# New pairing of the projection stages in a hybrid block on eight cores: keys with queries, state input with the first gate, values alone

## The edit

The stream's order is new: keys beside 12 of the 16 queries, then state input beside the last 4 queries and all 16 of the first gate, then values alone, then the second gate. Queries are taken from the window before the norm, which is applied when they leave the banks. The first unit is loaded and split in two parts, and 14 small matmuls on a tile of ones run ahead of the first. The states are ordered so that the four 32-row blocks of one S5 step lie in different row groups: the drive and output products of a step are issued over several row or column groups in place of one, and the drive is issued in two halves. The GLU's matmuls are 64 wide, in pairs. Most S5 jobs move to values, the second gate and behind it; six memory units follow branch a in place of being between its units. Banks are given out anew, and the side banks grow and shrink by stage.

```diff
-STREAM = [("s", SPLIT)] * (KD // 2)
-for _ in range(KD // 2):
-    STREAM += [("keys", 2 * KEYS), ("q", WIDE), ("q", WIDE)]
-for _ in range(KD // 2):
-    STREAM += [("values", 2 * KVH * P), ("ga", WIDE), ("ga", WIDE)]
-STREAM += [("gb", WIDE)] * KD + [("m", SPLIT)] * M_FIRST
-for _ in range(HEADS // 2):
-    STREAM += [("wa", WIDE)] * 2 + [("m", SPLIT)]
...
+Q_AFTER = (0, 1, 1, 2, 2, 2, 2, 2)
+S_AFTER = (("q", 2), ("q", 2), ("ga", 0), ("ga", 0), ("ga", 4), ("ga", 4), ("ga", 4), ("ga", 4))
+M_FIRST, M_MIDDLE, M_LAST = 2, 6, 4
+STREAM = []
+for _n in Q_AFTER:
+    STREAM += [("keys", 2 * KEYS)] + [("q", WIDE)] * _n
+for _name, _n in S_AFTER:
+    STREAM += [("s", SPLIT)] + [(_name, WIDE)] * _n
+STREAM += ([("values", 2 * KVH * P)] * (KD // 2) + [("gb", WIDE)] * KD + [("m", SPLIT)] * M_FIRST + [("wa", WIDE)] * HEADS
+           + [("m", SPLIT)] * M_MIDDLE + [("glu", WIDE), ("m", SPLIT)] + ([("wb", WIDE)] * 2 + [("m", SPLIT)]) * (SB // 2)
...
+            DRIVES = {0: 1, 1: 2, 2: 3}
+            def s5_drive(q, h):
...
+                    for n in range(2):
+                        for i in range(2):
+                            j = 2 * i + h
+                            r = slice(2 * GC * j, 2 * GC * (j + 1))
+                            at = (2 * h + n) * P
+                            ins = mm(open_banks[q, i][:, at:at + P], bbt[r, n, q, :], s_in[r, q, :], True, True)
...
-            def s5_drive(q):
-                def job():
-                    copied(pe, "s_in")
-                    r = slice(2 * GC * q, 2 * GC * (q + 1))
...
-                        for j in range(SB):
-                            ins = mm(b[:, j * P:(j + 1) * P], bbt[r, n, j, :], s_in[r, j, :], True, True)
...
             def s5_out(q):
...
-                    r = slice(2 * GC * q, 2 * GC * (q + 1))
-                    for j in range(SB):
-                        for n in range(2):
-                            ins = mm(b[r, j * WIN:(j + 1) * WIN], cc[:, n, j * SB + q, :], xs[:, n, j, :], n == 0, n == 1)
+                    for n in range(2):
+                        for j in range(SB):
+                            r = slice(2 * GC * j, 2 * GC * (j + 1))
+                            ins = mm(b[r, 0:WIN], cc[:, n, q * SB + j, :], xs[:, n, j, :], n == 0, n == 1)
...
+            pe.wait_ge(sem("ones_set"), 1)
+            for _ in range(WARM):
+                mm(bank[7][:, 0:P], ones[:, :], ones[:, :], True, True)
...
+            half_jobs = {(2, 0): [idx[0]], (2, 1): [idx[1], idx[2]], (3, 0): [idx[3], idx[4]], (3, 1): [idx[5]], (4, 0): [add_heads]}
+            ga_jobs = {1: [s5_turn(0, 0)], 2: [s5_turn(0, 1)], 14: [turn_s]}
...
+            values_jobs = {0: [s5_past(0, 0)], 1: [s5_past(0, 1)], 3: [s5_turn(1, 0), s5_turn(1, 1)], 4: [s5_drive(0, 0)],
+                           5: [s5_drive(0, 1)], 7: [s5_past(1, 0), s5_past(1, 1)]}
...
+            gb_jobs = {0: [spread_mask(0), spread_mask(1)], 1: [spread_mask(2)], 2: [turn_values, logits(0)],
+                       3: [logits(1), s5_turn(2, 0), s5_turn(2, 1)], 4: [turn_prob(0), logits(2)], 5: [turn_prob(1), weigh(0), s5_out(0), s5_drive(1, 0)],
+                       6: [logits(3), s5_drive(1, 1)], 7: [turn_prob(2), weigh(1)], 8: [logits(4), s5_past(2, 0), s5_past(2, 1)],
+                       9: [turn_prob(3), weigh(2)], 10: [logits(5)], 11: [turn_prob(4), weigh(3), s5_turn(3, 0), s5_turn(3, 1)],
+                       12: [turn_prob(5), s5_drive(2, 0)], 13: [weigh(4), s5_drive(2, 1)], 14: [s5_out(1)], 15: [weigh(5)]}
...
             for k in range(HEADS):
                 feature_unit("wa", k, lambda i: ya[:, i, :], wa_bank, wa_ready)
-                if k % 2 == 1:
-                    memory_unit(M_FIRST + k // 2)
-                if k in (0, 1):
-                    s5_drive_half(3, k)
                 if k == 5:
-                    s5_out(3)()
+                    s5_out(2)()
+            for k in range(M_MIDDLE):
+                memory_unit(M_FIRST + k)
+                if k < 4:
+                    last_drive(k // 2, k % 2)
+            s5_out(3)()
```

More of the change, by code:

```diff
@@ L93 @@
 INPUTS_AT = 3
+WARM = 14
+FIRST_PART = 352
 UP_PASSES = DFF // (2 * T)
@@ L155, in open_slots @@
     return late + s5 + mem + ring + [TAIL_SLOT, X_SLOT]
-M_AHEAD = 2.5
-ORDER = sorted(range(len(STREAM)), key=lambda u: u - M_AHEAD if STREAM[u][0] == "m" else u)
+AHEAD = {"m": 2.5, "s": 1.5}
+ORDER = sorted(range(len(STREAM)), key=lambda u: u - AHEAD.get(STREAM[u][0], 0))
 SLOT, USE, BEFORE, _last = {}, {}, {}, {}
@@ L238, in layer @@
         slots = ([ring[:, i, :] for i in range(RING)]
-                 + [x_area[:, 0:WIDE]] + [late[:, 0:WIDE]] + [s5_area[:, i * WIDE:(i + 1) * WIDE] for i in range(S5_SLOTS)]
+                 + [x_area[:, 0:WIDE]] + [tail] + [s5_area[:, i * WIDE:(i + 1) * WIDE] for i in range(S5_SLOTS)]
                  + [late[:, more + i * WIDE:more + (i + 1) * WIDE] for i in range(LATE_SLOTS - 1)] + [keys_area[:, 0:WIDE]]
@@ L262, in layer @@
         mem_chain = acc[:, 0:2, 0:M + MT]
-        work, mask, above = acc[0:SETS * S, 0, :], acc[0:SETS * S, 1, :], s_rows[0:SETS * S, 0, :]
-        equal = s_rows[0:SETS * S, 1, :]
+        work, mask, above = (acc[0:SETS * S, i, :] for i in range(SETS))
+        equal = relu[0:SETS * S, 1, :]
         prob_t = queries[:, SETS * HEADS * S:SETS * HEADS * S + 2 * T].rearrange("p (b c) -> p b c", b=2)
@@ L489, in s5_drive_half @@
-            def s5_drive_half(q, n):
-                r = slice(2 * GC * q, 2 * GC * (q + 1))
[L492 to L495, removed]
+                    copied(pe, f"powers{q}{n}")
+                    b = fill(f"past{q}{n}")
+                    for j in range(SB):
+                        at = q * P + j * 2 * GC
+                        ins = mm(b[:, j * PRE * 2 * GC:(j + 1) * PRE * 2 * GC], pw_t[:, n, j, :],
+                                 s_rows[:, :, at:at + 2 * GC], True, True)
@@ new lines, in job @@
+                    ended(ins, f"past{q}{n}")
+                return job
+            open_banks = {}
+            DRIVES = {0: 1, 1: 2, 2: 3}
+            def s5_drive(q, h):
+                def job():
+                    if h == 0:
+                        copied(pe, "s_in")
+                        copied(pe, "b_re")
+                        copied(pe, "b_im")
+                        for i in range(2):
+                            open_banks[q, i] = fill(f"drive{q}{i}")
+                    else:
+                        pe.wait_ge(sem("drive_half"), DRIVES[q])
+                    for n in range(2):
+                        for i in range(2):
+                            j = 2 * i + h
+                            r = slice(2 * GC * j, 2 * GC * (j + 1))
+                            at = (2 * h + n) * P
+                            ins = mm(open_banks[q, i][:, at:at + P], bbt[r, n, q, :], s_in[r, q, :], True, True)
+                            if h == 1 and n == 1:
+                                ended(ins, f"drive{q}{i}")
+                    if h == 0:
+                        ins.then_inc(sem("drive_half"), 1)
+                return job
@@ L575, in keys_unit @@
             def keys_unit(u):
[L577 to L582, removed]
+                w = need_parts(UNITS["keys"][u]) if u else (high(0), low(0))
+                for i in range(2):
+                    k = 2 * u + i
+                    if u == 0:
+                        pe.wait_ge(sem("w_lo" if i else "first_lo"), 1)
+                    pe.wait_ge(sem("x_lo_done"), k + 1)
+                    for j, at in enumerate(KEYS_AT):
+                        c = i * KEYS + at
                         ins = three(keys_bank[j][:, :], [a[:, c:c + P] for a in w], [a[:, k, :] for a in (x_hi, x_lo)],
@@ L585, in keys_unit, with q_unit, s_half @@
                 ins.then_inc(sem("units_done"), 1)
+            def q_unit(k):
+                pe.wait_ge(sem("window_kept"), k + 1)
+                feature_unit("q", k, window_at, q_bank)
+            def s_half(u, i):
+                w = need_parts(UNITS["s"][u])
+                k = 2 * u + i
+                for j in range(QT):
+                    if k == 0:
+                        pe.wait_ge(sem("wi_kept"), 1)
+                        pe.wait_ge(sem("keys_kept"), min(j, KVH) + 1)
+                    ins = three(s_bank[j][:, :], [a[:, k, j * P:(j + 1) * P] for a in (x_hi, x_lo)],
+                                [a[:, i * SSM:(i + 1) * SSM] for a in w], k == 0, k == KD - 1)
+                if i == 1:
+                    ins.then_inc(sem("units_done"), 1)
             def values_unit(u):
@@ L665, in ga_ready @@
[L665 to L681, removed]
@@ L693, in _ @@
-            for k in range(KD):
-                feature_unit("gb", k, window_at, gb_bank, gb_ready)
+            pe.wait_ge(sem("ones_set"), 1)
+            for _ in range(WARM):
+                mm(bank[7][:, 0:P], ones[:, :], ones[:, :], True, True)
+            q_jobs = {9: [turn_b], 13: [turn_wi]}
+            at = 0
```

(107 more changed lines are left out.)

460 lines of the change are left out of this document (232 added, 228 removed).

## The program it belongs to

```python
u = rms_norm(x, norm_mix)
q, k, v, qi, ki, wi, s_in, g_a, g_b = jnp.split(u @ w_in, offsets, axis=-1)
y_a = sparse_attention(q, k, v, qi, ki, wi * idx_w_scale, rel_bias)   # top 128 keys of relu(qi.ki) weighed by wi
y_b = s5_branch(s_in, lam_re, lam_im, log_dt, b_re, b_im, c_re, c_im, d, w_glu, b_glu)
z = sigmoid(g_a) * (y_a @ w_branch_a) + sigmoid(g_b) * (y_b @ w_branch_b)
x = x + z @ w_out
x = x + cross_attention(rms_norm(x, norm_cross), rms_norm(mem, norm_mem), w_cross_q, w_cross_kv, w_cross_o)
x = x + conv_ffn(rms_norm(x, norm_ffn), w_up, conv_w, conv_b, w_down)
return rms_norm(x, norm_final)
# S = 512 tokens, D = 2048, memory 256, S5 width 512, FFN 5632, all float32
```

## The kernel as it stood

| | before |
|---|---|
| time, median | 837.26 us |
| profiled execution, its own time | 838.13 us |
| its span (slowest core) | 836.3 us |
| spans of the eight cores | 828.4 to 836.3 us |
| TensorE busy | 730.6 us (87%) |
| TensorE busy in the first 336 us | 306.8 us |
| VectorE, ScalarE, GpSimd busy | 294.0, 141.9, 206.6 us |
| bytes moved by DMA | 257.21 MB, mean 308 GB/s |
| chain that ended last | PE 42%, DMA 20%, DVE 2% |

### Its profile

The page is one execution under the profiler, slowest core; times in us unless marked ns, Lnnn a source line. Parts: engine busy times, 40 slices in busy tenths (PEclk is TensorE's granted clock), DMA queues, the critical chain, the costliest instruction groups (busy, mean ns, idle before and its releaser), DMA issues.

```text
span 836.3 us, 19815 instructions; the slowest of 8 cores (828.4 to 836.3 us)
## 1 busy us (share of the span) xinstructions
PE 730.6 (87%) x9052; PEld 409.4 (49%) x9052; DVE 294.0 (35%) x484; ACT 141.9 (17%) x250; POOL 206.6 (25%) x300
## 2 busy tenths in 40 slices
PE   4999999999789889999958999999999986666654
PEld 4777888678668789554533323332332241111111
DVE  6972537687356756511312103030303032000001
ACT  7821211320142314220110101000000000000001
POOL 0887888943305000000000003030303032000000
PEclk9999999999999999999977999999999999999999
DMA  8958777889987799999999999999999999999994
GB/s 248 314 177 216 273 269 258 278 282 313 334 300 251 258 329 301 329 341 335 341 325 336 339 341 339 322 346 340 335 331 339 341 334 333 336 342 341 328 340 167
DMA packets 42116, 257.21 MB, mean 308 GB/s; under 512 B 4816, under 2 KB 4816, under 8 KB 14256
## 3 DMA queue, kind: packets, MB, share of 16 engines
q1 hardware_dynamic: 39888, 250.84, 89.0%
q10 hardware_dynamic: 2144, 5.10, 2.4%
HBM read 254.61 MB, written 1.18 MB: 306 GB/s over the span
## 4 chain that ended last, share of the span: by engine, by line
PE 42%; DMA 20%; DVE 2%; issue 1%; ACT 0%; DVEq 0%; SPq 0%; ACTq 0%
PE bank L386 41%; DMA ring<-wstream 8%; DMA late<-wstream 8%; DMA s_area<-wstream 4%; PE bank L423 1%; DVE s_area L896 0%; DVE late L896 0%; DVE s_rows L902 0%; ACT L1482 0%; DVE ring_parts L931 0%; DVE queries L1416 0%; DVE late L1472 0%; ACT queries L1719 0%; DVE acc L896 0%; DVE small L1405 0%
## 5 line engine op out<-in xcount | busy, mean ns | idle before, releaser
L1778 POOL TENSOR_TENSOR relu<-queries,par 128x1024 f32<-128x1024 f32 (+1 forms) x6 | 16.2, 2703 | 383.7 <-DVE queries L906 383.7
L1778 POOL TENSOR_TENSOR s_area<-s_area 128x512 f32<-128x512 f32 (+9 forms) x106 | 96.9, 914 | 34.9 <-ACT s_area L1485 27.1
L386 PE MATMUL bank<-ring,acc 128*32 128x512 f32 (+1 forms) x960 | 98.7, 550 | 1.4 <-DMA ring<-wstream 1.2
L386 PE MATMUL bank<-window,ring 128*64 128x66 f32 x2560 | 84.5, 225 | 8.0 <-issue 8.0
L386 PEld LDWEIGHTS bank<-window,ring 128*64 128x64 f32 x2560 | 79.1, 139 | 22.8 <-issue 22.0
L386 PE MATMUL bank<-x_area_parts,ring_parts 128*128 128x256 f32 (+1 forms) x352 | 81.7, 344 | 3.7 <-DVE ring_parts L931 2.1
L386 PE MATMUL bank<-ring_parts,x_area_parts 128*128 128x512 f32 x224 | 66.2, 401 | 10.9 <-DVE late_parts L991 10.9
L386 PE MATMUL bank<-s_area,acc 128*32 128x512 f32 (+1 forms) x624 | 67.3, 576 | 0.3 <-DMA s_area<-wstream 0.3
L931 DVE TENSOR_TENSOR ring_parts<-ring,ring_parts 128x1024 fp32r<-128x1024 f32 (+2 forms) x40 | 44.2, 1113 | 62.1 <-ACT ring_parts L1485 61.8
L386 PEld LDWEIGHTS bank<-x_area_parts,ring_parts 128*128 128x128 f32 x352 | 54.4, 192 | 19.8 <-issue 10.2
L386 PEld LDWEIGHTS bank<-ring,acc 128*32 128x32 f32 x960 | 30.4, 110 | 63.7 <-issue 56.1
(11 more groups left out here) (264 smaller groups left out, 915.8 us busy)
## 6 DMA issues: line engine op xcount, KB each, us to landing
ring<-wstream SPq DMA_DIRECT2D x106, 1024.0 KB, 16.3
s_area<-wstream SPq DMA_DIRECT2D x50, 1024.0 KB, 31.6
late<-wstream SPq DMA_DIRECT2D x26, 1024.0 KB, 23.0
x_area<-wstream SPq DMA_DIRECT2D x24, 1024.0 KB, 24.3
ring<-wstream SPq DMA_DIRECT2D x24, 512.0 KB, 9.8
keys_area<-wstream SPq DMA_DIRECT2D x11, 1024.0 KB, 25.6
late<-xt SPq DMA_DIRECT2D x16, 256.0 KB, 14.5
ring<-wstream SPq DMA_DIRECT2D x8, 336.0 KB, 11.7
```

The costliest lines, as they stand in the source:

```text
L386: return nc.tensor.matmul(out_, lhs, rhs, start=start, stop=stop)
L1778: return nc.gpsimd.tensor_tensor(out_, a, b, op)
```

## Measured

The edit cost 4.5% of the run time.

The changed kernel takes 880.26 us (median, 871.18 to 882.65) where the kernel before takes 838.72 beside it; the ratio is 1.0451, with a 95% interval of 1.0385 to 1.0516. It is slower by 4.5%. The forecast was 825 us. Its executions lie near 871 us, with a mean granted clock of TensorE of 0.95 or more on every core, or near 880, with 0.90 to 0.94 on one or more pairs of cores; the profiled one, with an own time of 872.69 us and a span of 869.5, is of the first kind.

A forecast was written before the change was run, and what follows sets the result against it. TensorE was taken to bound the kernel up to about 336 us and the weight stream the rest; savings of 3 + 5 + 4 = 12 us gave 825 us, range 808 to 841.

The forecast's parts named there:

- Step 1: Up to about 336 us TensorE sets the pace and the weight stream stalls on a full ring; afterwards the stream does.
- Step 2: Up to 336 us TensorE is busy 306.8 us; only its idle 29 us can go, under a ceiling of 64 us.
- Step 3: At the start, the 10.7 us wait for the first input's split shrinks by about 3 us.
- Step 4: At 210 to 231 us and other uneven spots up to 336, pairing state input and gate spreads load, saving 5 us.
- Step 5: State products: packing four over row or column groups, instead of one group, saves perhaps 4 us.
- Step 6: Second gate, read as 510 matmuls in 30.50 us: state products moved there lengthen it by what they leave earlier, so cancel.
- Step 7: State chain starts some 150 us later, holds back the GLU; stream stalls 15 to 20 us behind 336: about 845 us.
- the rival: Keys stage onward: the experiments' theory that the new pairing starves the stream and TensorE's waits only show it; no chance given.

The follow-up runs named there:

- the third reordering: Against the changed kernel, VectorE and ScalarE split memory units 6 and 7 before taking the last state step's drive; alone 870.18 us, ratio 1.0372.
- the three reorderings: Changed kernel with keys-stage start reordered, last two values splits before the first drive's turn, memory splits before the last drive; 859.34 us, ratio 1.0235.
- the first four experiments: Changed kernel with start reordered, values splits first, memory splits first, then all three: 867.61, 869.69, 870.18 and 859.34 us.

## Looking back

### Why the prediction was wrong

**The main cause.** The change was to be 12 us faster and is 36 to 38 us slower by its ratios (1.0451 and 1.0435 in two measurements). The new order makes TensorE wait in three places ahead of the output projection: 13.8 us at the end of the keys stage, 5.95 us among the values, and 12.6 us (6.03, 1.76, 2.64 and 2.20) around the last state drive (the product that feeds the last step of the state chain) and the GLU; and behind each wait TensorE works at a lower clock for a while. About half of the loss, 2.0 to 2.2 points, went when three groups of small jobs were moved, with the new pairing, the packing and all the work kept: the ratio came down to 1.0235. Of the waits themselves this took about 10 us off the first, 2.3 off the second (the rest moved to the softmax) and 3.2 off the third. With the third reordering replaced by an earlier end of the state chain the ratio was 1.0176, on the chip on which the change as it is had 1.0435. The last 1.8 points were not removed.

**Step 1: TensorE sets the pace until 336 us, the stream behind it.** Right as a reading of the kernel before, where the stream ran at 175 GB/s while TensorE was busy all of a 21 us window. It failed as a premise for the new order. With twelve queries beside the keys the first stage takes bytes as fast as they come: 317 GB/s at 42 to 63 us, with TensorE busy 19.50 of 21 us. The unit for the last keys landed at 69 us, 4 us after TensorE had run out of what it was allowed to do, and the end of x hangs on it.

**Step 2: what can go is TensorE's idle 29 us.** This is the step that failed. The prediction summed up gains of 12 us and put nothing on the other side for waits that the new order itself would make; they came to 32 us (13.8, 5.95 and 12.6). The idle time ahead of the output projection was 30.6 us (342 less 311.45 busy) and grew to 54.8 (384.6 less 329.77), though 5.9 us of the old idle time are now filled with the small matmuls on ones. The busy time grew too, by 18.3 us: 5.9 of them are these small matmuls, 6.5 are memory units that lie further ahead, packing saved 5.2, and the some 11 us that are left are, by this estimate, the same work at a mean granted clock of 0.93 in place of 0.99.

The prediction did not look, job by job, at what each job now stands behind. TensorE takes its jobs in the order of the program: the sums of squares stood ahead of two ready queries (4 us of work), and the wait ran from 64.8 to 78.6 us. With the queries ahead of them, and VectorE's work on the state inputs and bias rows done while x still arrived, it was 3.40 us.

VectorE, too, takes its jobs in order: the splits of the units that TensorE wanted next stood behind a job that needed TensorE's own latest output, which makes the wait a round trip over three engines (drive, ScalarE's copy, VectorE's turn, then the split). The wait of 5.95 us went from its place when only the order on VectorE was changed, and 4.36 us came back in the second gate, where the softmax on VectorE stands behind the scan and the turn back of the first state step. The Trainium skill says in "PSUM — Partial Sum Buffer", Engine vs sequencer instructions, that the queues of ScalarE and VectorE are strict FIFO; the trace agrees, as in these places.

A stalled TensorE then comes back slow: the granted clock was 0.62 in the window of the first wait, 0.85 and 0.78 in those of the other two, against 1.00 in the windows at 42, 126 and 189 us; the pair of matmuls behind the first wait took 2.05 us, in the kernel before 1.02.

**Step 3: 3 us at the first input.** Right: the first three-product matmul started at 10.7 us and starts at 7.8.

**Step 4: 5 us from a more even load on the stream.** Not found. The stream has new breaks instead: 115 GB/s at 126 to 147 us, where two state-input units have no gate beside them, and 106 at 189 to 210, where values run alone.

**Step 5: 4 us from packing.** Right, and nearly to size. In the kernel before, one output step and one drive:

```profile
260.07 1.11 PE L386 MATMUL bank<-s_area 128*32 128x66 f32 x16
261.11 2.05 PE L386 MATMUL bank<-s_in,s_area 32*128 32x128 f32 x16
```

In the changed kernel, where the drive is in two halves:

```profile
262.12 0.44 PE L398 MATMUL bank<-s_area 128*32 128x66 f32 x16
...
266.52 0.71 PE L398 MATMUL bank<-s_in,s_area 32*128 32x128 f32 x8
```

An output step takes 0.67 us less and a drive 2.05 less 2 x 0.71, 0.63 less; with four of each 5.2 us. The page "TensorE: Matmul & The Clock Gate" of the Trainium skill, Part 3, says that small matmuls on separate row or column groups of the array run at the same time, and these rows agree.

**Step 6: S5 jobs moved to the second gate cancel with what they leave.** This rested on a row that was misread: the 510 matmuls in 30.50 us from 303.63 us on are not the second gate but the second half of branch a with its memory units, the GLU and most of branch b, as TensorE's timeline of before shows:

```profile
303.63 2.82 PE L386 MATMUL bank<-x_area_parts,ring_parts 128*128 128x256 f32 x12 [2.15 <-DVE ring_parts L931]
...
322.85 3.68 PE L386 MATMUL bank<-gel,ring 128*128 128x66 f32 x32
...
329.28 2.09 PE L386 MATMUL bank<-y,x_area 128*64 128x66 f32 x64
```

The second gate ran from 221.5 to 286.9 us with TensorE busy 59.3 of 65.4 us. (The first of these lines is also a small wait of the kind at issue, 2.15 us for a memory split behind the last state drive; the new order made it 6.03.) The step is wrong in its second half too. With the first two places reordered and the state chain ended earlier, the mask starts at 222.7 us, against 221.5 before: the front gave nothing back for the jobs it had lost. From mask to branch a it is 71.9 us in place of 65.4, of which 3.7 are TensorE's wait for the softmax, with no such wait in the kernel before. Those 6.5 us, 3.3 from branch a to the GLU (45.8 less 36.0, less 6.5 for two moved memory units) and 3.5 at a late memory split behind the GLU are where most of the last 15 us stand in the trace. That is a place, not a cause that was tested.

**Step 7: the way to the other side.** The late state chain at the GLU was named, as a stall of the stream of 15 to 20 us and 845 us in all. The late chain was there, but it showed as waits of TensorE, 12.6 us with the splits that stand behind it, and not as a stall of the stream. Issuing the drives ahead of the memory units, in place of only moving the splits, took about 0.6 points, on two chips and with intervals that meet. The other two waits were not foreseen, and the range (808 to 841) left out even the 845 us of this one.

**What the rival was worth.** That the pairing itself asks for more bytes than the stream brings was tested by taking four queries out of the keys stage: 1.0245 against 1.0235 with the three reorderings, and on top of the earlier chain, on one chip, 853.97 us against 846.92. That is no gain, and in the second case a loss. Yet sorted by clock it looks otherwise: cores with a mean clock of 0.97 or more ended on average 4 us earlier with fewer queries (835.3 and 836.0 us) than without (839.8), still 10 us behind such cores of the kernel before (825.4), while cores at 0.91 ended at 848.4 to 853.6. So some 10 us, 1.2%, are lost with the clock held, and what the pairing costs beyond that is mixed up with the clock; its cause stays open.

### What to carry to other kernels

When stages are paired anew, write down for every small job in an in-order engine what it waits for and what ready work stands behind it; here a job of 2 us stood at the head of a wait of 13.8, and reordering brought it to 3.4. Then look where the wait goes: of 5.95 us that vanished in one place, about 4 came back one stage later on the same engine. Never put a short job that feeds the busiest engine behind one that waits for that engine's latest output. Idle time in the profile of before is a gain only if the new order is shown to have something ready to fill it.

### What was not expected of the hardware

The granted clock of TensorE is not one number for a chip, nor always for a die of four cores: in several runs it went by pairs. In the run with fewer queries and the earlier chain cores 0 and 1 had means of 0.980 and 0.970, 2 and 3 0.915 and 0.908, 4 and 5 0.915 and 0.910, 6 and 7 0.974 and 0.978. (On the chip of the first four experiments no pair stood out: all eight cores were at 0.87 to 0.93 in all executions but one, in the kernel before too.) Core 4 stood at 0.81 of 2.4 GHz through 126 us in which TensorE was busy 122.4, that is between its two levels of 1.2 and 2.4 GHz, and not because it had been idle; cores 4 and 0 of that run, with one program, ended 22 us apart (853.1 and 830.7 us). The same slow clock cost next to nothing where the stream set the pace: a core of the kernel before with 0.80 from 420 to 588 us ended at 834.9 us, the slowest of its run at 836.3.

"TensorE: Matmul & The Clock Gate" in the Trainium skill, Seeing it yourself, tells of such a state at 13/16 (81.2%) under dense matmuls, and says that it takes the whole die; the 0.81 agrees, the whole die does not for these runs, and here the measurement decides.
